# Attention of a two-layer decoder: other places for the first and last rounds of tiles, and every tile turned on TensorE

## The chip, the cores and the metric

The kernel runs on one core of a Trainium2 chip. The metric is the device time of one execution in microseconds (us). The core's engines are TensorE (PE in the profile, PEld for its weight loads), VectorE (DVE), ScalarE (ACT), GpSimd (POOL) and SyncE (SP, which issues most of the transfers). Each engine works through its own queue of instructions in order and waits on semaphores for the others.

## What is computed

Two layers over 512 positions and a width of 1024, in float32, then a final RMSNorm. Each layer runs a gated linear recurrence (RG-LRU) and a sparse attention (NSA) side by side and projects both back. Cut to what matters here:

```python
def hybrid_layer(x, g, w_in, ...):
    h = rmsnorm(x, g)
    z = h @ w_in                       # u, g_lru, q, g_nsa, k/v three times, gates
    u_lru, g_lru, q, g_nsa, kc, vc, ks, vs, kwn, vwn, gate_logits = split(z)
    y_lru = rg_lru(conv(u_lru), ...)
    # 8 heads of 64 in 2 groups; 31 compressed keys; selected and window keys
    o_cmp, p_cmp = cmp_attention(q, compress(kc), compress(vc))
    idx, ok = selection_indices(p_cmp, S)
    o_slc = slc_attention(rope(q), rope(ks), vs, idx, ok)   # softmax(s) @ v
    o_win = win_attention(rope(q), rope(kwn), vwn)          # softmax(s) @ v
    y_nsa = gates[0] * o_cmp + gates[1] * o_slc + gates[2] * o_win
    y = concat([y_lru * silu(g_lru), y_nsa * silu(g_nsa)])
    return x + y @ w_out
```

## The kernel before

**Products in three.** A float32 product is done as three products of split operands (high by high, low by high, high by low; L1637 to L1639). One such triple of 128 by 128 by 512 is called a *piece* here. ScalarE makes the high part of a weight (HI, L987), VectorE the low part (LO, L1238), and VectorE takes a finished product out of PSUM (EV and FE, L1287).

**One list of steps.** The function `schedule` makes one long list of steps, and each engine walks it and carries out the steps that are its own. The order of the list is thus the order of every engine's queue. `attention(l)` writes the part of a layer's attention; the steps ahead of it (the projections called gate, vs and vw, and the first steps of attention) are written in `schedule` itself.

**The steps of attention.** The scores of a unit (one block of 128 queries, one branch and a pair of heads) go through these steps:

- S: TensorE multiplies queries by keys and adds the causal mask (L1717, L1725). A step of scores fills two PSUM banks, s_ps0 and s_ps1 or z_ps1 and t_ps1, in turn.
- MX and EX: VectorE takes the row minimum (L1525), ScalarE the exponentials (L1165), two halves of a step apart (each half four exponentials in the first steps).
- CS1 and CS2: the same softmax for the compressed keys, over all heads at once: VectorE finds the minimum and subtracts it (L1506, L1507), ScalarE takes one exponential (L1146), VectorE sums, inverts, multiplies by the gate and the row's mask (L1511 to L1516), and multiplies (L1518).
- T: TensorE turns a tile of probabilities by four 128 by 128 transposes (L1740 for a tile of probabilities, P; L1745 for one of compressed probabilities, C), and ScalarE copies it out of PSUM (L1174). The step B turns the coefficients (the inverse sums times gates, which K makes on VectorE), L1750, and ScalarE copies them too (L1183).
- D and DX: the first tile of each of the sets 3 to 12 (the set `FAR`, ten tiles per layer) is not turned on TensorE. VectorE turns it in 32 by 32 blocks (L1534), and four transfers of 64 KB on SP's queue put the blocks in place (L876).
- W: TensorE weighs the values with the turned probabilities (L1778). O: VectorE scales and adds the result.

**Twelve sets.** `SETS` cuts the tiles of a layer into twelve sets of three or four (the later ones hold one C tile or four P tiles). For each set the loop of `attention` writes: the turns with pieces between them, then the next two steps of scores with their minima and exponentials, then W. While ScalarE and VectorE work on one set, TensorE works on the turns and products of another. The pieces that fill the gaps between turns are the projections gn0 to gn3 (eight pieces each) and the output projection of the LRU half (OL0 to OL3); what is left of them follows behind the last set. `PIECES` says how many pieces stand between a set's turns and how many behind its W. At most three turns stand ahead of the scores; a fourth stands behind them, just ahead of W.

**PSUM banks.** In sets 1 to 10 all turned tiles go through one bank, t_ps0, and the last two sets use three banks. The pieces inside attention all use one bank, z_ps0, from a point on that the class of the plan fixes (`free = 1`).

**Around the change.** The first step of scores stands in `schedule` among the pieces of vw, the second stands in `attention` behind gn0's eight pieces; CS2 stands behind the exponentials of the second step. Y, YH and YL make and split the gated attention output of a block of 128 rows (L1574, L1102, L1433) within the sets 6, 8 and 10.

Of the kernel before, what the change touches and what calls it, by code (L numbers as in the profile page):

```python
# [29 lines left out]
D_MODEL, SEQ, DEPTH = 1024, 512, 2  # L30
# [24 lines left out]
PIECES = (((8, 4),) + ((4, 0),) * 9 + ((2, 0), (0, 0)), ((8, 4), (4, 4)) + ((4, 0),) * 10)  # L55
COEFS_AT = ((), ((0, 0),), ((0, 1),), ((1, 0),), ((1, 1),), (), ((2, 0),), (), ((2, 1),), (), ((3, 0),), ((3, 1),), ())
SPREAD_AT = ((), ((0, 0),), ((0, 1),), ((1, 0),), ((1, 1),), (), ((2, 0),), (), ((2, 1),), (), ((3, 0),), (), ((3, 1),))
# [68 lines left out]
FAR = {tiles[0] for tiles in SETS[2:]}  # L126
# [3 lines left out]
def attention(l):  # L130
# [46 lines left out]
    def exps(step, half):  # L177
        return ("EX", step, half)
# [9 lines left out]
    step = steps.pop(0)  # L188
# [11 lines left out]
    for n, tiles in enumerate(SETS, 1):  # L200
        before, behind = PIECES[l][n - 1]
        near = [("T", key) for key in tiles if key not in FAR]
        turns = near[:3]
        turns += [("T", ("B", *group)) for group in SPREAD_AT[n] if n > 1]
        rest = near[3:]
        if n == 2:
            turns[2:] = turns[:1:-1]
        gaps = max(1, len(turns) - 1)
        share = [before * (gaps - at) // gaps - before * (gaps - at - 1) // gaps for at in range(gaps)] + [0]
        share = share[:len(turns)]  # L210
        for at, turn in enumerate(turns):
            add(turn)
            if at == 0:
                if late:
                    add(late)
                add(*(("O", *group) for group in ended(n - 1) if group not in COEFS_AT[n]))
                add(*(("K", *group) for group in COEFS_AT[n]))
            if at == 1:
                add(*tanhs)
                if n < len(SETS) and SETS[n][0] in FAR:  # L220
                    add(("D", SETS[n][0]))
                add(*silus)
# [22 lines left out]
        if n == 1:  # L245
            add(*(("T", ("B", *group)) for group in SPREAD_AT[n]))
        fill(behind)
        lows = 0
# [14 lines left out]
def schedule():  # L263
    s = []
    for l in range(DEPTH):
# [63 lines left out]
        first = score_steps()[0]  # L329
        add(("LO",), ("GAFF",))  # L330
        z("vw", (("TURN", "vs"), ("TURNE", "vs"), ("S", first), ("MX", first, 0), ("MX", first, 1), ("EX", first, 0), ("EX", first, 1)))
# [26 lines left out]
class Plan:  # L358


    def __init__(self, sched):
# [5 lines left out]
        for st in sched:  # L367
# [3 lines left out]
            if k == "ZP" and st[3] == 0:  # L371
                self.split.append(("Z", *st[1:3]))
                self.use(self.z, ("Z", *st[1:3]), "dve", 3)
# [6 lines left out]
            elif k == "TURN" and st[2] == LAST:  # L380
# [70 lines left out]
        for key in self.turns:  # L451
            place = [tiles.index(key[1:]) for tiles in SETS[-2:] if key[1:] in tiles]
            self.turn_bank.append(place[0] - 1 if place else 0)
            earlier = [n for n, bank in enumerate(self.turn_bank[:-1]) if bank == self.turn_bank[-1]]
            self.bank_turns.append(earlier[-1] if earlier else -1)
# [33 lines left out]
    @staticmethod  # L489
    def use(uses, key, who, banks):  # L490

        def last(bank):
            return max((n for n, u in enumerate(uses) if u[2] == bank), default=-1)
        bank = min(range(banks), key=last)
        uses.append((key, who, bank, last(bank)))
# [7 lines left out]
def hybrid_trunk(nc, x, norm_g, w_in, conv_w, conv_b, lru_wa, lru_ba, lru_wi, lru_bi, lru_lambda,  # L503
# [10 lines left out]
    with ctx:  # L514
# [243 lines left out]
        def _(sync):  # L758
# [99 lines left out]
            for at, st in enumerate(sched):  # L858
                kind = st[0]
                if kind == "CS2" and st[1] == DEPTH - 1:  # L860
# [343 lines left out]
        def _(dve):  # L1204
# [162 lines left out]
            for st in sched:  # L1367
# [140 lines left out]
                elif kind == "CS2":  # L1508
                    l = st[1]
# [8 lines left out]
                    dve.tensor_tensor(sc3, sc3, spread(rsc), ALU.mult).then_inc(cs_ok, 1)  # L1518
# [427 lines left out]
```

## Time and profile before

| What | Value |
|---|---|
| Three runs | 556.56 us median (556.08 to 559.33) |
| Profiled execution | 558.27 us, of which the span is 556.5 us |
| TensorE busy | 532.4 us, 96% of the span |
| Weight loads (beside TensorE) | 395.2 us, 71% |
| VectorE busy | 382.8 us, 69% |
| ScalarE busy | 310.7 us, 56% |
| GpSimd busy | 47.2 us, 8% |
| Transfers | 55.17 MB |

The span is the time from the first to the last instruction of the profiled execution. An engine's share of it says how much of the span it worked; matmuls are pipelined, so TensorE's busy time counts overlapping rows once, and a row's start is more exact than its end. In a row of a timeline the brackets give the idle time of the engine just before the instruction and the instruction or transfer that ended it. PEclk is the clock that TensorE was granted, as a share of its full 2.4 GHz. The first attention stretch (layer 0) lies at about 131 to 256 us, the second (layer 1) at about 402 to 528 us.

### The profile page before, as it was taken

What the parts mean: (1) busy time and instruction counts of PE and PEld (TensorE: products, weight loads), DVE (VectorE), ACT (ScalarE), POOL (GpSimd) and SP (SyncE); (2) the same over time, 40 slices, a digit from 0 to 9 for tenths busy, and PEclk for the clock granted to TensorE, in tenths of its full rate; (3) what the DMA queues carried; (4) which work ended last, traced back from release to release, by engine and by line L of the source; (5) the groups of instructions that cost most, each with busy time, mean ns of one, the idle gap of its engine ahead of it and who ended that gap; (6) DMA issues with size and microseconds to landing.
All of it is one profiled execution on the core that took longest, in us unless ns stands there. A gap on an engine that the chain in (4) does not pass through costs nothing.

```text
span 556.5 us, 8583 instructions
## 1 busy us (share of the span) xinstructions
PE 532.4 (96%) x3087; PEld 395.2 (71%) x3087; DVE 382.8 (69%) x622; ACT 310.7 (56%) x623; POOL 47.2 (8%) x88
## 2 busy tenths in 40 slices
PE   8999999999888999998999999999997899999995
PEld 7767867878665666666887687778775577666784
DVE  3596996789656577764656679668976757686542
ACT  5756743736565666662643683553565566666522
POOL 4101101120000000000430110012100000000000
PEclk9999999999997999998999999999999999999999
DMA  9776394455212123220423656635532122210113
GB/s 265 203 208 171 94 210 83 96 116 141 76 39 58 34 63 77 66 68 19 113 77 97 184 133 160 119 96 119 128 115 69 40 61 56 61 38 20 39 39 114
DMA packets 103578, 55.17 MB, mean 99 GB/s; under 512 B 42208, under 2 KB 101744, under 8 KB 103536
## 3 DMA queue, kind: packets, MB, share of 16 engines
q1 hardware_dynamic: 100384, 50.15, 36.0%
q0 software_dynamic: 1536, 3.15, 2.3%
q10 hardware_dynamic: 1616, 1.32, 0.8%
q8 instruction: 25, 0.41, 0.3%
q14 instruction: 17, 0.14, 0.1%
HBM read 44.12 MB, written 2.10 MB: 83 GB/s over the span
## 4 chain that ended last, share of the span: by engine, by line
PE 42%; DVE 5%; issue 3%; ACT 3%; DMA 1%; SPq 1%; POOL 0%; POOLq 0%; DVEq 0%; ACTq 0%
PE z_ps L1637 7%; PE z_ps L1639 7%; PE z_ps L1638 7%; PE o_ps L1637 2%; PE a_ps L1778 2%; PE o_ps L1639 2%; PE o_ps L1638 2%; PE s_ps L1717 2%; PE t_ps L1740 2%; ACT probs L1165 1%; PE o_ps L1778 1%; DVE mn L1525 1%; PE z_ps L1673 1%; PE z_ps L1671 1%; PE z_ps L1672 1%
## 5 line engine op out<-in xcount | busy, mean ns | idle before, releaser
L1637 PE MATMUL z_ps<-h_hi,w_hi 128*128 128x512 f32 x248 | 102.3, 412 | 0.5 <-DVE E L1287 0.5
L1638 PE MATMUL z_ps<-h_lo,w_hi 128*128 128x512 f32 x248 | 97.5, 393 | 0.0
L1639 PE MATMUL z_ps<-h_hi,w_lo 128*128 128x512 f32 x248 | 97.5, 393 | 0.0
L987 ACT ACTIVATE w_hi<-stage 128x1024 fp32r<-128x1024 f32 x54 | 57.0, 1056 | 58.3 <-PE z_ps L1639 32.9
L1238 DVE TENSOR_TENSOR w_lo<-stage,w_hi 128x1024 fp32r<-128x1024 f32 x54 | 65.9, 1221 | 6.8 <-ACT w_hi L987 6.1
L1174 ACT ACTIVATE probsT<-t_ps 128x512 f32<-128x512 f32 (+1 forms) x68 | 40.5, 595 | 43.5 <-PE t_ps L1740 31.4
L1637 PEld LDWEIGHTS z_ps<-h_hi,w_hi 128*128 128x128 f32 x248 | 47.1, 190 | 14.2 <-issue 4.5
L1639 PEld LDWEIGHTS z_ps<-h_hi,w_lo 128*128 128x128 f32 x248 | 47.0, 189 | 10.5
L1638 PEld LDWEIGHTS z_ps<-h_lo,w_hi 128*128 128x128 f32 x248 | 47.1, 190 | 8.4 <-issue 0.2
L1525 DVE TENSOR_REDUCE mn<-s_ps 128x1 f32<-128x384 f32 (+3 forms) x44 | 26.2, 638 | 32.7 <-PE s_ps L1725 32.6
L1165 ACT ACTIVATE probs<-s_ps,mn 128x128 f32<-128x128 f32 (+3 forms) x64 | 33.1, 526 | 16.9 <-DVE mn L1525 16.7
L1637 PE MATMUL o_ps<-h_hi,w_hi 128*128 128x512 f32 x104 | 42.2, 405 | 0.0
L1639 PE MATMUL o_ps<-h_hi,w_lo 128*128 128x512 f32 x104 | 40.6, 390 | 0.0
L1638 PE MATMUL o_ps<-h_lo,w_hi 128*128 128x512 f32 x104 | 40.6, 390 | 0.0
L968 POOL DMA_DIRECT2D swp<-E x48 | 24.1, 508 | 177.4 <-DVE E L1284 103.5
L1740 PEld LDWEIGHTS t_ps<-ident,probs 128*128 128x128 f32 x208 | 24.2, 143 | 18.1 <-issue 8.8
L1740 PE MATMUL t_ps<-ident,probs 128*128 128x128 f32 x208 | 33.8, 286 | 3.4 <-ACT probsT L1174 3.4
L1534 DVE STREAM_TRANSPOSE swp<-probs 128x512 f32<-128x512 f32 x20 | 22.0, 1100 | 14.1 <-ACT probs L1165 11.4
L1637 PE MATMUL z_ps<-y_hi,w_hi 128*128 128x512 f32 x64 | 28.7, 448 | 0.0
L1778 PE MATMUL o_ps<-probsT,v_sb 128*64 128x256 f32 x208 | 26.6, 386 | 0.0
L1639 PE MATMUL z_ps<-y_hi,w_lo 128*128 128x512 f32 x64 | 25.5, 398 | 0.0
L1638 PE MATMUL z_ps<-y_lo,w_hi 128*128 128x512 f32 x64 | 25.3, 395 | 0.0
(266 smaller groups left out, 1053.1 us busy)
## 6 DMA issues: line engine op xcount, KB each, us to landing
stage<-in_w_in SPq DMA_DIRECT2D x27, 512.0 KB, 4.1
stage<-in_w_in SPq DMA_DIRECT2D x34, 256.0 KB, 3.9
probsT<-swp SPq DMA_DIRECT2D x80, 64.0 KB, 2.1
stage<-in_cmp_k_w SPq DMA_DIRECT2D x8, 512.0 KB, 4.0
stage<-in_cmp_v_w SPq DMA_DIRECT2D x8, 512.0 KB, 4.4
stage<-in_w_out SPq DMA_DIRECT2D x8, 512.0 KB, 3.4
stage<-in_w_out SPq DMA_DIRECT2D x16, 256.0 KB, 3.9
swp<-E POOLq DMA_DIRECT2D x48, 64.0 KB, 2.3
```

Of the source, the lines that this page charges most:

```text
L968: pool.dma_start(swp[32 * a:32 * a + 32, n % N_SWP, :], e_slot((l, name))[32 * (a ^ 1):32 * (a ^ 1) + 32, :]).then_inc(swapped[n % N_SWP], 16)
L987: act.activation(split_into(n)[0], stage_of(key), ACT.Copy).then_inc(hi_split, 1)
L1165: act.activation(probs[:, 4 * pair + 2 * g + r, c0:c0 + W], scored(m, g)[:, at * W:(at + 1) * W], ACT.Exp, scale=-1.0, bias=mn[:, m % 2, g ...
L1174: act.activation(slot_of(key)[0:rows, :], turn_bank(n)[0:rows, :], ACT.Copy).then_inc(pt_act, 1)
L1238: dve.tensor_tensor(lo, stage_of(plan.split[n]), hi.bitcast(F32), ALU.subtract).then_inc(lo_dve, 1)
L1525: dve.tensor_reduce(mn[:, m % 2, g, 0:many], scored(m, g)[:, 0:many * W].rearrange("p (h w) -> p h w", h=many), AX.X, ALU.min).then_inc(mi ...
L1534: dve.transpose(swp[:, f % N_SWP, :].rearrange("p (c h a) -> p c h a", c=4, h=4), probs[:, 4 * pair:4 * pair + 4, c0:c0 + P].rearrange("p ...
L1637: pe.matmul(bank, w_hi[:, slot, at:at + P], x_hi, start=first, stop=False)
L1638: pe.matmul(bank, w_hi[:, slot, at:at + P], x_lo, start=False, stop=False)
L1639: ins = pe.matmul(bank, w_lo[:, slot, at:at + P], x_hi, start=False, stop=last)
L1740: ins = pe.transpose(bank[:, j * P:(j + 1) * P], probs[:, 4 * pair + j, c0:c0 + P], ident[:, :])
L1778: ins = pe.matmul(o_bank(l, i, b)[g * HD:(g + 1) * HD, pair * N_PAIR_COL:(pair + 1) * N_PAIR_COL], v, turned, start=first, stop=last, skip ...
```

## The change

`PIECES` now holds one number per set instead of two, the pieces between the turns; none stand behind W:

```diff
-PIECES = (((8, 4),) + ((4, 0),) * 9 + ((2, 0), (0, 0)), ((8, 4), (4, 4)) + ((4, 0),) * 10)
+PIECES = ((8, 8) + (4,) * 8 + (2, 0), (8, 8, 8) + (4,) * 9)
-SPREAD_AT = (...)
-FAR = {tiles[0] for tiles in SETS[2:]}
+FAR = set()
```

With `FAR` empty, no tile goes through the block transposition and the transfers: 20 of L1534 and 80 of L876 go, and 20 turns with 20 copies come.

The second step of scores, with its minima and exponentials, moves out of `attention` into `schedule`, directly behind the first. CS2 is cut in two: its sums and factors stand ahead of gn0's eviction, and the product behind ScalarE's splits:

```diff
-    steps = score_steps()[1:]
+    steps = score_steps()[2:]
...
-    step = steps.pop(0)
     fill(2)
     add(("TURN", LAST), ("TURNE", LAST))
     fill(N_START - 2)
-    add(("S", step))
+    add(("CS2", 0))
     close()
-    add(("MX", step, 0), ("MX", step, 1))
     split("HI")
-    add(exps(step, 0), exps(step, 1), *tanhs, ("CS2",), *silus)
+    add(("CS2", 1), *tanhs, *silus)
     split("LO")
```

All turns of a set stand ahead of the scores. The coefficients' turns (B) stand among them in sets 1, 2 and the last but one, and otherwise behind the scores, between the exponentials:

```diff
-        before, behind = PIECES[l][n - 1]
-        near = [("T", key) for key in tiles if key not in FAR]
-        turns = near[:3]
-        turns += [("T", ("B", *group)) for group in SPREAD_AT[n] if n > 1]
-        rest = near[3:]
-        if n == 2:
-            turns[2:] = turns[:1:-1]
+        before = PIECES[l][n - 1]
+        turns = [("T", key) for key in tiles if key not in FAR]
+        coefs = [("T", ("B", *group)) for group in COEFS_AT[n]]
+        if n in (1, 2, len(SETS) - 1):
+            turns += coefs
+            coefs = []
+            if n == 2:
+                turns[2:] = [turns[-1], *turns[2:-1]]
...
-            add(("S", b), ("MX", b, 0), ("MX", b, 1), exps(a, 0), exps(a, 1), exps(b, 0))
+            add(("S", b), ("MX", b, 0), ("MX", b, 1), exps(a, 0), exps(a, 1), *coefs, exps(b, 0))
...
-        add(*rest, *(("W", key) for key in tiles))
+        add(*(("W", key) for key in tiles))
```

In `schedule`, the steps around vw, and the banks that the projections are given:

```diff
-        z("vw", (("TURN", "vs"), ("TURNE", "vs"), ("S", first), ("MX", first, 0), ("MX", first, 1), ("EX", first, 0), ("EX", first, 1)))
+        z("vw", (("TURN", "vs"), ("TURNE", "vs"), ("S", first), ("MX", first, 0), ("MX", first, 1), ("S", second), ("MX", second, 0), ("MX", second, 1),
+                 *(("EX", step, half) for step in (first, second) for half in range(2))))
...
-                self.use(self.z, ("Z", *st[1:3]), "dve", 3)
+                self.use(self.z, ("Z", *st[1:3]), "dve", 3, {"gate": 1, "vs": 0, LAST: 2}.get(st[2]))
```

On VectorE, at the first round of layer 0, the order is as follows before (E<-z_ps0 is the eviction of vw, E<-z_ps1 that of gn0, the rows on cmpb the compressed softmax):

```order
L1525 TENSOR_REDUCE mn<-s_ps1 128x4
L1287 TENSOR_TENSOR E<-z_ps0,rstd 128x512
L1506 TENSOR_REDUCE mnc<-cmpb 128x32
L1507 TENSOR_TENSOR cmpb<-cmpb,mnc 128x992
L1238 TENSOR_TENSOR w_lo<-stage,w_hi 128x1024
L1287 TENSOR_TENSOR E<-z_ps1,rstd 128x512
L1525 TENSOR_REDUCE mn<-z_ps1 128x4
L1525 TENSOR_REDUCE mn<-t_ps1 128x4
L1511 TENSOR_REDUCE rsc<-cmpb 128x32
```

and with the change, where vw is in o_ps0 and gn0 in z_ps0 (line numbers here and below are those of the changed file):

```order
L1522 TENSOR_REDUCE mn<-s_ps1 128x4
L1522 TENSOR_REDUCE mn<-z_ps1 128x4
L1522 TENSOR_REDUCE mn<-t_ps1 128x4
L1282 TENSOR_TENSOR E<-o_ps0,rstd 128x512
L1501 TENSOR_REDUCE mnc<-cmpb 128x32
L1502 TENSOR_TENSOR cmpb<-cmpb,mnc 128x992
L1233 TENSOR_TENSOR w_lo<-stage,w_hi 128x1024
L1509 TENSOR_REDUCE rsc<-cmpb 128x32
L1510 RECIPROCAL rsc<-rsc 128x32
L1513 TENSOR_TENSOR rsc<-rsc,gates 128x32
L1514 TENSOR_TENSOR rsc<-rsc,row_ok 128x32
L1282 TENSOR_TENSOR E<-z_ps0,rstd 128x512
```

The minima of the second step moved ahead of vw's eviction, and the sums and factors of the compressed softmax moved ahead of gn0's.

On TensorE, at set 6 of layer 0, the turns (L1740, L1745, L1750) stand as follows before, ahead of the scores (L1717):

```order
L1740 MATMUL t_ps0<-ident,probs 128x128 x4
L1637 MATMUL z_ps0<-y_hi,w_hi 128x512
L1638 MATMUL z_ps0<-y_lo,w_hi 128x512
L1639 MATMUL z_ps0<-y_hi,w_lo 128x512
L1745 MATMUL t_ps0<-ident,cmpb 31x128 x4
L1637 MATMUL z_ps0<-y_hi,w_hi 128x512
L1638 MATMUL z_ps0<-y_lo,w_hi 128x512
L1639 MATMUL z_ps0<-y_hi,w_lo 128x512
L1750 MATMUL t_ps0<-ident,probsT 128x128 x4
L1717 MATMUL s_ps0<-k_st,q_st 128x384
```

and with the change:

```order
L1737 MATMUL t_ps0<-ident,probs 128x128 x4
L1634 MATMUL z_ps0<-y_hi,w_hi 128x512
L1635 MATMUL z_ps0<-y_lo,w_hi 128x512
L1636 MATMUL z_ps0<-y_hi,w_lo 128x512
L1742 MATMUL t_ps0<-ident,cmpb 31x128 x4
L1714 MATMUL s_ps0<-k_st,q_st 128x384
```

The coefficients' turn is no longer there. It stands behind the same set's scores now, between their mask (L1722) and W (L1775):

```order
L1722 MATMUL z_ps1<-causal_b,ident_b 128x64
L1722 MATMUL t_ps1<-causal_b,ident_b 128x64
L1747 MATMUL t_ps0<-ident,probsT 128x128 x4
L1775 MATMUL o_ps0<-probsT,v_sb 64x256 x6
L1775 MATMUL a_ps0<-probsT,vc_sb 64x256 x2
L1737 MATMUL t_ps0<-ident,probs 128x128 x4
```

In the version before, W followed the mask directly at this place.

## Rows read from the trace of the kernel before

**Rows 1.** The page: span, busy time of each engine, a costly group.

```profile
span 556.5 us, 8583 instructions
...
PE 532.4 (96%) x3087; PEld 395.2 (71%) x3087; DVE 382.8 (69%) x622; ACT 310.7 (56%) x623; POOL 47.2 (8%) x88
...
L1534 DVE STREAM_TRANSPOSE swp<-probs 128x512 f32<-128x512 f32 x20 | 22.0, 1100 | 14.1 <-ACT probs L1165 11.4
```

**Rows 2.** Timeline of TensorE, layer 0: start, us, what [idle before, what ended it].

```profile
142.46 0.38 PE L1717 MATMUL z_ps<-k_st,q_st 64*128 64x256 f32 x1 [0.78 <-DVE E L1287]
...
148.83 0.66 PE L1740 MATMUL t_ps<-ident,probs 128*128 128x128 f32 x4 [1.70 <-ACT probsT L1174]
...
158.21 0.65 PE L1778 MATMUL a_ps<-probsT,v_sb 128*64 128x256 f32 x4 [1.48 <-ACT probsT L1174]
...
253.11 2.88 PE L1778 MATMUL a_ps<-probsT,v_sb 128*64 128x256 f32 x16 [2.02 <-DMA probsT<-swp]
```

**Rows 3.** Timeline of TensorE, layer 1.

```profile
418.91 0.66 PE L1740 MATMUL t_ps<-ident,probs 128*128 128x128 f32 x4 [1.72 <-ACT probsT L1174]
```

**Rows 4.** Timelines of TensorE and ScalarE: turns, pieces and copies, layer 0, set 4.

```profile
185.57 0.58 ACT L1165 ACTIVATE probs<-t_ps,mn 128x384 f32<-128x384 f32 x1
...
186.26 0.60 PE L1740 MATMUL t_ps<-ident,probs 128*128 128x128 f32 x4
...
186.61 0.48 PE L1637 MATMUL z_ps<-h_hi,w_hi 128*128 128x512 f32 x1
...
186.89 0.60 ACT L1174 ACTIVATE probsT<-t_ps 128x512 f32<-128x512 f32 x1 [0.66 <-PE t_ps L1740]
186.93 0.39 PE L1638 MATMUL z_ps<-h_lo,w_hi 128*128 128x512 f32 x1
...
187.16 0.40 PE L1639 MATMUL z_ps<-h_hi,w_lo 128*128 128x512 f32 x1
...
187.55 0.66 PE L1740 MATMUL t_ps<-ident,probs 128*128 128x128 f32 x4
```

**Rows 5.** Stretches: length, busy of PE, PEld, DVE, ACT, POOL, PEclk, DMA, GB/s.

```profile
200.00:240.00 40.00, 38.94 (x279) 26.25 (x277) 29.55 (x50) 26.34 (x60) 0.00 (x0) 1.00 0.25 60
172.60:179.00 6.40, 6.39 (x21) 4.72 (x22) 3.13 (x7) 2.29 (x7) 0.00 (x0) 0.51 0.43 105
254.00:257.50 3.50, 3.50 (x14) 2.01 (x11) 1.38 (x2) 0.00 (x0) 0.00 (x0) 0.52 0.02 5
```

**Rows 6.** Timelines of VectorE and TensorE in layer 0, set 8.

```profile
219.75 1.10 DVE L1534 STREAM_TRANSPOSE swp<-probs 128x512 f32<-128x512 f32 x1 [0.85 <-DMA probsT<-swp]
...
222.62 0.66 PE L1750 MATMUL t_ps<-ident,probsT 128*128 128x128 f32 x4 [0.37 <-ACT probsT L1174]
```

**Rows 7.** Timeline of TensorE, layer 0, a turn directly ahead of W.

```profile
154.62 0.66 PE L1740 MATMUL t_ps<-ident,probs 128*128 128x128 f32 x4
155.21 0.65 PE L1778 MATMUL o_ps<-probsT,v_sb 128*64 128x256 f32 x4
```

**Rows 8.** Timelines of ScalarE, VectorE and TensorE, first round of layer 0.

```profile
135.26 0.36 ACT L1165 ACTIVATE probs<-s_ps,mn 128x128 f32<-128x128 f32 x1
...
137.31 1.09 ACT L987 ACTIVATE w_hi<-stage 128x1024 fp32r<-128x1024 f32 x1
...
138.86 1.22 DVE L1238 TENSOR_TENSOR w_lo<-stage,w_hi 128x1024 fp32r<-128x1024 f32 x1
...
141.29 0.39 PE L1639 MATMUL z_ps<-h_hi,w_lo 128*128 128x512 f32 x1
...
141.72 0.69 DVE L1287 TENSOR_TENSOR E<-z_ps,rstd 128x512 f32<-128x512 f32 x1 [1.64 <-PE z_ps L1639]
...
143.72 0.65 PE L1740 MATMUL t_ps<-ident,probs 128*128 128x128 f32 x4
...
145.09 1.18 DVE L1511 TENSOR_REDUCE rsc<-cmpb 128x32 f32<-128x992 f32 x1
...
147.16 1.19 DVE L1518 TENSOR_TENSOR cmpb<-cmpb,rsc 128x992 f32<-128x992 f32 x1
```

More of the change, by code:

```diff
@@ L54 @@
 N_START = KT
-PIECES = (((8, 4),) + ((4, 0),) * 9 + ((2, 0), (0, 0)), ((8, 4), (4, 4)) + ((4, 0),) * 10)
+PIECES = ((8, 8) + (4,) * 8 + (2, 0), (8, 8, 8) + (4,) * 9)
 COEFS_AT = ((), ((0, 0),), ((0, 1),), ((1, 0),), ((1, 1),), (), ((2, 0),), (), ((2, 1),), (), ((3, 0),), ((3, 1),), ())
-SPREAD_AT = ((), ((0, 0),), ((0, 1),), ((1, 0),), ((1, 1),), (), ((2, 0),), (), ((2, 1),), (), ((3, 0),), (), ((3, 1),))
 GATED_AT = {6: 0, 8: 1, 10: 2}
@@ L200, in attention @@
     for n, tiles in enumerate(SETS, 1):
-        before, behind = PIECES[l][n - 1]
-        near = [("T", key) for key in tiles if key not in FAR]
-        turns = near[:3]
-        turns += [("T", ("B", *group)) for group in SPREAD_AT[n] if n > 1]
-        rest = near[3:]
-        if n == 2:
-            turns[2:] = turns[:1:-1]
+        before = PIECES[l][n - 1]
[6 more added lines that the diff above has]
+                turns[2:] = [turns[-1], *turns[2:-1]]
         gaps = max(1, len(turns) - 1)
         share = [before * (gaps - at) // gaps - before * (gaps - at - 1) // gaps for at in range(gaps)] + [0]
-        share = share[:len(turns)]
         for at, turn in enumerate(turns):
@@ L244, in attention @@
         add(*(("LO",) for _ in range(lows)))
[L245 to L248, printed above, removed]
     i = TT - 1
@@ L328, in schedule @@
         add(("TURN", "gate"), ("TURNE", "gate"), ("EV", "vs"), ("ROPE", "q3"), ("RHI", "q3"), ("YL", 3), ("LOW", "q3"))
-        first = score_steps()[0]
+        first, second = score_steps()[:2]
         add(("LO",), ("GAFF",))
-        z("vw", (("TURN", "vs"), ("TURNE", "vs"), ("S", first), ("MX", first, 0), ("MX", first, 1), ("EX", first, 0), ("EX", first, 1)))
+        z("vw", (("TURN", "vs"), ("TURNE", "vs"), ("S", first), ("MX", first, 0), ("MX", first, 1), ("S", second), ("MX", second, 0), ("MX", second, 1),
+                 *(("EX", step, half) for step in (first, second) for half in range(2))))
         add(("EV", "vw"), ("CS1",), ("LO",))
@@ L379, in __init__ @@
                     self.use(self.z, ("ON", st[1], 2 * st[2] + mm), "out", 2)
-            elif k == "TURN" and st[2] == LAST:
+            elif k == "S" and st[2] == score_steps()[1]:
                 free, self.z_before[st[1]] = 1, max(n for n, used in enumerate(self.z) if used[2] == 1)
@@ L451, in __init__ @@
         for key in self.turns:
-            place = [tiles.index(key[1:]) for tiles in SETS[-2:] if key[1:] in tiles]
-            self.turn_bank.append(place[0] - 1 if place else 0)
+            place = [tiles.index(key[1:]) - (tiles[0] in FAR) for tiles in SETS[-2:] if key[1:] in tiles]
+            self.turn_bank.append(place[0] % 3 if place else 0)
             earlier = [n for n, bank in enumerate(self.turn_bank[:-1]) if bank == self.turn_bank[-1]]
@@ L489, in use @@
     @staticmethod
-    def use(uses, key, who, banks):
+    def use(uses, key, who, banks, bank=None):
         def last(bank):
             return max((n for n, u in enumerate(uses) if u[2] == bank), default=-1)
-        bank = min(range(banks), key=last)
+        if bank is None:
+            bank = min(range(banks), key=last)
         uses.append((key, who, bank, last(bank)))
@@ L859, in _ @@
                 kind = st[0]
-                if kind == "CS2" and st[1] == DEPTH - 1:
+                if st == ("CS2", DEPTH - 1, 0):
                     sync.wait_ge(rot_ok, len(plan.rope))
@@ L1508, in _ @@
                 elif kind == "CS2":
-                    l = st[1]
+                    _, l, last = st
+                    if last:
+                        dve.tensor_tensor(sc3, sc3, spread(rsc), ALU.mult).then_inc(cs_ok, 1)
+                        continue
                     dve.wait_ge(cs_exp, l + 1)
@@ L1517, in _ @@
                                            row_ok[:, :].rearrange("p (i a) -> p i a", a=1).to_broadcast([P, TT, 8]), ALU.mult))
-                    dve.tensor_tensor(sc3, sc3, spread(rsc), ALU.mult).then_inc(cs_ok, 1)
                 elif kind == "MX":
```

## The prediction, made before the change was timed

> **What bounds the kernel now.** I read the busy table of the page first, then the stretches, then TensorE's own timeline through the two attention stretches (about 131 to 256 us and 402 to 528 us). TensorE is busy for 532.4 of 556.5 us [rows 1], so it is the bound, and a change helps only by taking waits or work off it. Where it waits in attention is seen in its timeline: in layer 0 five long waits, 0.78, 1.70, 1.48, 1.51 and 2.02 us (the fourth is like the third and is not shown) [rows 2]; in layer 1 three of the same pattern, 1.72, 1.49 and 1.51 us (the first is shown) [rows 3]. A matmul of a piece lasts 0.39 us but the next starts 0.23 us after it [rows 4], so its last 0.16 us is busy time that a wait adds too, except where smaller matmuls stood ahead (the first and the last); measured between starts the eight cost 0.85 + 1.86 + 1.66 + 1.67 + 2.07 and 1.88 + 1.66 + 1.68 = 13.3 us. Two of them are followed by a spell at 1.2 GHz instead of 2.4: the granted clock is 0.51 over 6.4 us and 0.52 over 3.5 us [rows 5].
>
> **What goes.** (a) First round: step 2 of the scores stood behind gn0, so ScalarE did its eight exponentials ahead of the first turned tile, and the next T waited: 0.85 + 1.86 in layer 0, 1.88 in layer 1. With S2 ahead of the second half of vw this is gone: 4.6 us. (b) In sets 1 and 2 the last T stood behind the scores and its eviction behind six exponentials, so W waited; now all T stand ahead of S: 1.66 + 1.67 + 1.66 + 1.68 = 6.7 us. (c) The wait for the transfers of the block-transposed tile in layer 0's last set: 2.1 us. (d) The two low-clock spells: 6.4 x 0.49 + 3.5 x 0.48 = 4.8 us, since the waits they follow go. (e) In sets 6, 8 and 10 of both layers B waits for ScalarE, which waits for Y on VectorE, which stands behind the block transposition (1.10 us, itself 0.85 us late for a buffer) [rows 6]. Six such waits, 0.34, 0.37 (shown), 0.35, 0.29, 0.55 and 0.66: 2.6 us; with the transposition gone Y is almost 2 us earlier and T4, which now stands there, should wait for none of it. (f) Set 2 and layer 1's set 3 get more pieces between T's: six short waits of 0.16 us, 1.0 us. Sum 21.8 us.
>
> **What comes.** (g) Twenty tiles more are turned, 80 transposes. Between pieces a T costs 186.93 - 186.26 - 0.23 = 0.44 us [rows 4]: 8.8 us. The bounds are 0.35 (186.26 to 186.61, the start of the next piece) and 0.66 us, the longest duration of a T there: 7.0 to 13.2 us; I take 0.44 because it is the shift of the following matmul itself. (h) Five B's per layer move behind S2: there T to W takes 0.59 us [rows 7] instead of 0.44: 1.5 us. (i) All T of sets 1 to 10 share one bank, so a T can start only when ScalarE has copied the one before: 186.26 T, 186.89 copy; 187.16 would be followed at 187.39, yet T comes at 187.55 [rows 4]. The hand-over is thus about 1.29 us, and one piece between two T's fills 1.13. Sets 5, 7 and 9 get four T's with 2, 1, 1 pieces between (before: three with 2, 2): two waits of 0.16 each, six sets, 1.9 us. Layer 0's set 11 now has T4 and B back to back on that bank: 1.29 - 0.44 = 0.85; layer 1's has a piece between: 0.16. Together 2.9 us. (j) The first round gets a new wait. All F pieces of attention use the one bank z_ps0, so gn1 can start only when VectorE has evicted gn0, and only one T stands between. From the trace's times: the first eight exponentials end at 137.31, where ScalarE's split starts (six of them in the 2.05 us from 135.26, 0.34 each); the second eight now follow, 8 x 0.34 = 2.7 us, to 140.05; ScalarE's split takes 1.09 us, to 141.1; VectorE's split (1.22 us) waits for it and ends at 142.3; the softmax sums and factors (145.09 to 147.16, so 2.07 us) end at 144.4; only then comes the eviction of gn0, 0.7 us: 145.1 [rows 8]. TensorE is done with gn0 at 141.29 + 0.23, plus 1.26 us for the second S that now lies ahead (142.46 to 143.72) [rows 2, 8], so 142.8; with one T it stands at 143.2. Wait: 1.9 us per layer, 3.8 us. Bounds: 0.5 us if the eviction came first, 0.69 us more if it were queued behind the product with the factors as well. Sum of what comes: 8.8 + 1.5 + 2.9 + 3.8 = 17.0 us.
>
> VectorE's 20 block transpositions (22 us) [rows 1] and SP's 80 transfers go, ScalarE gets 20 copies of 0.60 us [rows 4], 0.6 us per set of 7 to 9 us. None of this counts by itself: ScalarE is busy for about two thirds of these stretches, and the cover of (i) is exactly that it is idle before a copy (0.66 us before the one at 186.89). Were that cover gone, each hand-over would grow. The weight loads lose a neighbour on SP's queue, but no long wait of TensorE in these stretches ends on a weight load, so I count nothing. The moved banks (vw in o_ps, vs and gn0 in z_ps0) are free well ahead of use.
>
> **Sum.** 17.0 - 21.8 = -4.8 us. The sum is made on the profiled execution, 558.27 us, and gives 553.5. The median of the three runs is 556.56, 1.7 us less. If that difference lies in the profiling, the change gives 551.8; if in how much low clock an execution had, the new time, which has none, stays at 553.5. I say **553.0 us**, 0.6% faster.
>
> **Rivals.** *The clock falls again* (chance 0.15). Seven waits of 1.5 us and more stand in the rows, and two were followed by 1.2 GHz; the 1.70 us wait at 148.83, which is like the new one at its place, was not. If a spell follows (j) in one or both layers, 1.7 to 3.1 us each come back: 555 to 559 us, still within 1%. The Trainium skill, "TensorE: Matmul & The Clock Gate", section "A second HAM failure mode: psum-queue depth-cycling", holds that many short idles while the engine cycles through PSUM banks can make the clock swing; here the sets with two short waits each ran at 1.00 between 200 and 240 us [rows 5], so the trace does not bear it out for waits of this size.
>
> *The new waits are not there* (0.18). ScalarE and VectorE are relieved of the transposition's chain, and the eviction of gn0 or the hand-overs may be quicker than I trace. Without (i) or with (j) at its lower bound, 2.8 to 2.9 us less: 550.1; with both 547.3. Either is faster by over 1%. Against: (j) is an order written into VectorE's queue, and the 1.29 us hand-over is seen in nearly every set.
>
> *The hand-over becomes the bound* (0.12, the other side). If in each of the 32 gaps with one piece (two in each of sets 3 to 10, both layers) ScalarE puts one exponential (0.58 us) [rows 4] ahead of the copy, the gap is 1.29 + 0.58 us and the change costs 32 x 0.58 = 18.6 us more: 572 us, 2.7% slower. It decides (slower by over 1%) from 9 / 32 = 0.28 us per gap. For it: one more copy per set, and B's copy now sits between the exponentials. Against: that exponential stands after T1 by the order, where two pieces lie between, and ScalarE sat idle 0.66 us before the next copy. The Trainium skill, "Perfetto Trace Analysis", section "Optimizing Tensor Performance", wants independent groups rotated through several PSUM banks so that eviction overlaps the next group. The change puts more on one bank, against that rule; the trace agrees that one bank costs 0.16 us where one piece separates two T's, and shows no more.
>
> **How the numbers follow.** The forecast has 0.55, low clock again 0.15, no new waits 0.18, hand-over as bound 0.12. The range is 548.5 to 559.0: below it lies half of the no-waits case, above it the hand-over case. A measurement of this kernel tells about 1% from no change (5.6 us): faster means under 551.0, slower over 562.1. Faster: 0.18 and 0.10 of the forecast's own spread (552 less a microsecond or so), 0.28; slower 0.12; the rest, 0.60, within 1%. The likeliest case's own range is 550.5 to 555.5.
>
> **What would show it.** In the new profile: no wait for a transfer in attention; T at 0.44 us in 20 more places; a wait of about 1.9 us on the first piece of gn1, ended by VectorE's eviction, once per layer; none at W in sets 1 and 2; 0.16 us at T3 and T4 of sets 5, 7, 9, and about 0.85 at B of layer 0's set 11; granted clock 1.00 from 131 us to the end of attention in both layers. I am wrong if T to T is longer than 1.3 us in most sets, if a copy stands behind an exponential, if gn1 waits for something else, or if the clock falls without a long wait ahead of it.

## The result, and the profile after

The change brought half a per cent: 555.34 us, the median of 20 runs (553.47 to 558.22), against 558.10 us before (20 runs, 554.32 to 563.67). The ratio is 0.995, with a 95% interval from 0.993 to 0.997. The profiled execution took 555.5 us, its span is 553.7.

The page of the changed kernel, its span and busy table; they answer to [rows 1]:

```profile
span 553.7 us, 8656 instructions
...
PE 539.4 (97%) x3167; PEld 401.9 (73%) x3167; DVE 361.7 (65%) x602; ACT 320.1 (58%) x643; POOL 46.8 (8%) x88
```

TensorE carries out 80 matmuls more and is busy 7.0 us longer, in a span that is 2.8 us shorter. The waits that the prediction named went. Here are all its waits over 0.3 us from the first round of layer 0 to the end of layer 1's attention (timeline of TensorE: start, us, what, then in brackets the idle time before it and what ended it), with the turn that stands ahead of the first:

```profile
142.31 0.60 PE L1737 MATMUL t_ps<-ident,probs 128*128 128x128 f32 x4
145.02 0.52 PE L1634 MATMUL z_ps<-h_hi,w_hi 128*128 128x512 f32 x1 [2.12 <-DVE E L1282]
...
246.55 0.66 PE L1747 MATMUL t_ps<-ident,probsT 128*128 128x128 f32 x4 [0.69 <-ACT probsT L1169]
...
412.76 0.47 PE L1634 MATMUL z_ps<-h_hi,w_hi 128*128 128x512 f32 x1 [2.08 <-DVE E L1282]
```

The eight long waits of [rows 2, 3] are gone, and so are the six behind Y [rows 6]. What is left is the new wait of gn1's first piece in each layer, ended by VectorE's eviction of gn0, and the coefficients' turn of layer 0's set 11. VectorE's timeline at that place in layer 0 (the split, the sums and the factors of the compressed softmax, then the eviction):

```profile
140.97 1.23 DVE L1233 TENSOR_TENSOR w_lo<-stage,w_hi 128x1024 fp32r<-128x1024 f32 x1 [1.25 <-ACT w_hi L982]
142.12 1.18 DVE L1509 TENSOR_REDUCE rsc<-cmpb 128x32 f32<-128x992 f32 x1
...
143.96 0.19 DVE L1514 TENSOR_TENSOR rsc<-rsc,row_ok 128x32 f32<-128x32 f32 x1
144.19 0.69 DVE L1282 TENSOR_TENSOR E<-z_ps,rstd 128x512 f32<-128x512 f32 x1
```

It is the order that the prediction traced: the eviction starts at 144.19, though gn0 was done by 142.6. The clock answers to [rows 5]; the columns are stretch, length, busy time of PE, PEld, DVE, ACT and POOL, granted clock, DMA share and GB/s:

```profile
145.00:148.45 3.45, 3.43 (x11) 2.83 (x12) 3.38 (x6) 1.03 (x2) 0.00 (x0) 0.54 0.03 9
200.00:240.00 40.00, 40.00 (x295) 26.12 (x292) 22.60 (x40) 26.70 (x58) 0.00 (x0) 1.00 0.10 27
250.00:253.00 3.00, 3.00 (x26) 1.96 (x25) 0.00 (x1) 1.77 (x4) 0.00 (x0) 1.00 0.00 0
```

The two spells at 1.2 GHz of [rows 5] are gone, and one came: directly behind the new wait in layer 0.

**Where the 2.8 us are.** I lined up the first matmul of W in each set, before and after, on TensorE's timelines. The shift (after less before, us) grows by the amounts in the last column:

| set | layer 0: before, after | shift | step | layer 1: before, after | shift | step |
|---|---|---|---|---|---|---|
| 1 | 155.20, 156.11 | +0.91 | +0.91 | 425.27, 422.24 | -3.04 | -0.87 |
| 2 | 169.59, 167.85 | -1.74 | -2.64 | 439.68, 433.98 | -5.70 | -2.67 |
| 3 | 182.50, 176.94 | -5.55 | -3.82 | 452.71, 445.42 | -7.28 | -1.58 |
| 4 | 191.00, 186.04 | -4.97 | +0.59 | 461.20, 454.52 | -6.69 | +0.60 |
| 5 | 198.63, 194.49 | -4.14 | +0.83 | 468.83, 462.97 | -5.86 | +0.83 |
| 6 | 207.59, 203.69 | -3.91 | +0.23 | 477.74, 472.16 | -5.58 | +0.28 |
| 7 | 215.72, 212.65 | -3.08 | +0.83 | 485.87, 481.12 | -4.75 | +0.83 |
| 8 | 225.06, 222.20 | -2.87 | +0.21 | 495.40, 490.68 | -4.72 | +0.02 |
| 9 | 233.20, 231.19 | -2.01 | +0.86 | 503.55, 499.67 | -3.88 | +0.85 |
| 10 | 242.41, 240.63 | -1.78 | +0.23 | 513.06, 509.11 | -3.95 | -0.07 |
| 11 | 247.21, 247.14 | -0.07 | +1.71 | 519.17, 516.30 | -2.87 | +1.08 |
| 12 | 253.11, 250.94 | -2.16 | -2.09 | 526.16, 523.30 | -2.86 | +0.01 |

The gain is made in the first three sets, and most of it is given back in the sets 4 to 11; layer 0's set 12 gains 2.09 us again, the wait for the transfers. The clock hides in these steps: 3.4 us of the 3.82 in layer 0's set 3 are the long spell of before, and set 1 contains the spell of the changed kernel. In attention the trace of before has 6.83 and 3.41 us at half clock, the one of after 3.41, and half of each is lost: 3.4 us less. That is more than the 2.8 us by which the span is shorter, so without the clock the changed kernel's profiled execution is 0.6 us longer.

The other executions say the same. The time that an execution loses to low clock is about (1 - granted clock) x span. For the changed kernel that is 2.8 us in the median of 20 executions (0.6 to 4.4), for the one before 4.4 us in the median of the 41 that ran beside the experiments (1.1 to 9.0). What remains is 553.1 and 552.9 us: the half per cent is less time at low clock, and the rest of the change comes out even. About 1 us of each loss costs nothing: in every profile the clock also falls behind TensorE's last matmul (in the one of after that matmul starts at 547.4 us and the clock falls at 551.5), which makes 0.6 to 1.8 us of the loss.

### The profile page after: what moved, and what is told of

Same layout as the page of the kernel before. It is cut to its first block, busy times and chain, and to the rows that moved or that the text cites. A ratio compares the mean times of both kernels' runs of the same rounds, so it can differ in the third digit from the quotient of the medians.

```text
span 553.7 us, 8656 instructions
## 1 busy us (share of the span) xinstructions
PE 539.4 (97%) x3167; PEld 401.9 (73%) x3167; DVE 361.7 (65%) x602; ACT 320.1 (58%) x643; POOL 46.8 (8%) x88
## 4 chain that ended last, share of the span: by engine, by line
PE 69%; DVE 16%; issue 5%; ACT 4%; SPq 4%; DMA 2%; POOL 0%; POOLq 0%; DVEq 0%; ACTq 0%
PE z_ps L1634 10%; PE z_ps L1636 10%; PE z_ps L1635 10%; PE t_ps L1737 7%; PE o_ps L1775 5%; PE a_ps L1775 4%; PE s_ps L1714 3%; PE z_ps L1714 3%; PE o_ps L1634 2%; DVE w_lo L1233 2%; PE o_ps L1636 2%; PE o_ps L1635 2%; ACT probs L1160 2%; PE t_ps L1747 2%; DVE E L1282 2%
## 5 line engine op out<-in xcount | busy, mean ns | idle before, releaser
L1169 ACT ACTIVATE probsT<-t_ps 128x512 f32<-128x512 f32 (+1 forms) x88 | 52.5, 596 | 53.7 <-PE t_ps L1737 42.9
L1737 PEld LDWEIGHTS t_ps<-ident,probs 128*128 128x128 f32 x288 | 32.8, 142 | 21.0 <-ACT probsT L1169 9.4
L1737 PE MATMUL t_ps<-ident,probs 128*128 128x128 f32 x288 | 46.0, 283 | 0.0
L1775 PE MATMUL o_ps<-probsT,v_sb 128*64 128x256 f32 x208 | 26.6, 386 | 0.0
L1634 PEld LDWEIGHTS o_ps<-h_hi,w_hi 128*128 128x128 f32 x104 | 19.5, 188 | 5.9 <-issue 2.0
```

What stands on the lines that cost most here:

```text
L1169: act.activation(slot_of(key)[0:rows, :], turn_bank(n)[0:rows, :], ACT.Copy).then_inc(pt_act, 1)
L1634: pe.matmul(bank, w_hi[:, slot, at:at + P], x_hi, start=first, stop=False)
L1737: ins = pe.transpose(bank[:, j * P:(j + 1) * P], probs[:, 4 * pair + j, c0:c0 + P], ident[:, :])
L1775: ins = pe.matmul(o_bank(l, i, b)[g * HD:(g + 1) * HD, pair * N_PAIR_COL:(pair + 1) * N_PAIR_COL], v, turned, start=first, stop=last, skip ...
```

## The experiments

The theory: the change joins a gain (the first round and the loop) and a loss (every tile on TensorE) of about the same size; the new wait is nothing but VectorE's order; the low clock behind it is that wait's. The rivals: the wait has another cause, the spell comes without it, the transposition on VectorE costs as much as it saves. The runs of before beside these had medians of 557.4 to 558.7 us.

**One pair of steps exchanged**: evict_first.

```diff
-    add(("CS2", 0))
     close()
+    add(("CS2", 0))
```

> The changed kernel with one pair of steps exchanged: VectorE evicts gn0 first and takes the sums and factors of the compressed softmax behind it. Theory (the 2.1 us wait of gn1 in each layer is only the order on VectorE, and the spell at 1.2 GHz behind it in layer 0 comes from that wait): VectorE's split ends at 142.2, gn0 at about 142.5, the eviction takes 0.7, so gn1 starts at about 143.3 in place of 145.0; the wait falls from 2.1 to about 0.5 us in both layers (3.2 us less) and the low clock behind it goes (1.7 us less): 555.3 - 4.9 = 550.4 us, clock 0.999 in nearly every execution. Rival 1 (the wait has another cause, a late split or a late weight): gn1 still waits about 2 us, 555 us. Rival 2 (the spell doesn't hang on the wait): the wait goes and the clock stays at 0.995 in about half of the executions, 552 us.

Measured 550.4 us (550.1 to 551.0), ratio to before 0.987 (0.985 to 0.990). Timelines of VectorE and TensorE at the same place, and of TensorE in layer 1:

```profile
142.86 0.69 DVE L1282 TENSOR_TENSOR E<-z_ps,rstd 128x512 f32<-128x512 f32 x1 [0.32 <-PE z_ps L1636]
...
143.70 0.47 PE L1634 MATMUL z_ps<-h_hi,w_hi 128*128 128x512 f32 x1 [0.44 <-DVE E L1282]
...
408.26 0.47 PE L1634 MATMUL z_ps<-h_hi,w_hi 128*128 128x512 f32 x1 [0.44 <-DVE E L1282]
```

The wait is 0.44 us, and both stretches of attention run at full clock (columns as above):

```profile
131.00:251.00 120.00, 118.88 (x848) 83.18 (x847) 72.94 (x126) 80.16 (x203) 0.00 (x0) 1.00 0.16 45
400.00:522.00 122.00, 121.56 (x843) 85.99 (x842) 73.42 (x125) 81.17 (x201) 0.00 (x0) 1.00 0.12 34
```

The six executions lie at granted clocks of 0.997 and more and lose 1.1 us in the median, in the profile all of it behind the last matmul. Twelve of the twenty of the changed kernel lie at 0.995 or less, and the median loses 2.8. Both parts of the theory hold, and the two rivals fall.

**The block transposition back**: far_back, and far_but_last, which leaves the last set on TensorE.

```diff
-FAR = set()
+FAR = {tiles[0] for tiles in SETS[2:]}      (far_but_last: SETS[2:-1])
```

> The changed kernel with the first tile of sets 3 to 12 turned by VectorE's block transposition and transfers again, everything else placed as in the change. Theory (turning the 20 tiles on TensorE costs 0.44 us each and 0.4 us more in the six sets that then have four turns on one bank, and what the transfers cost was one wait in the last set of layer 0): 555.3 - 8.8 - 2.4, and back come that wait, 2.1 us, and a spell of low clock behind it, 1.7 us: 547.9 us. Rival 1 (with all turns ahead of the scores the transfers land too late, and W waits for them in most sets, some 0.5 us each): about 558 us. Rival 2 (the transposition on VectorE delays Y and the minima as before, so that nothing is gained on balance): 555 us.

> As the run with the block transposition back, but the first tile of the last set is still turned on TensorE in both layers. Theory: 18 turns of 0.44 us and 2.4 us of hand-overs less than the change, and no wait for transfers at the end of layer 0: 555.3 - 7.9 - 2.4 = 545.0 us. Rival (transfers late in most sets): a wait for a transfer ahead of W in many sets, 556 us. If only the last set's transfers were late, this run is 2.9 us faster than the one with all of them back (2.1 and 1.7 less, 0.9 for two turns more).

Measured 540.6 us (539.8 to 542.2) and 541.2 us (540.0 to 542.6), ratios 0.970 (0.967 to 0.973) and 0.971 (0.968 to 0.973). The loss was twice what I had expected (14.8 us in place of 7.4; 13.7 without the clock). In fifteen of the sixteen sets 3 to 10, not in six, W gains 0.81 to 0.87 us on the changed kernel. The sixteenth is layer 1's set 3, whose eight pieces leave two or three in every gap; there it gains 0.47, little more than the turn alone. The timelines show why; the last three turns of layer 0's set 6 with the change, with ScalarE's copies, and then the three turns with the transposition back:

```profile
198.40 0.60 PE L1737 MATMUL t_ps<-ident,probs 128*128 128x128 f32 x4
...
199.03 0.60 ACT L1169 ACTIVATE probsT<-t_ps 128x512 f32<-128x512 f32 x1 [0.66 <-PE t_ps L1737]
...
199.69 0.66 PE L1737 MATMUL t_ps<-ident,probs 128*128 128x128 f32 x4
...
200.38 0.60 ACT L1169 ACTIVATE probsT<-t_ps 128x512 f32<-128x512 f32 x1 [0.23 <-PE t_ps L1737]
...
201.03 0.62 PE L1742 MATMUL t_ps<-ident,cmpb 128*31 128x128 f32 x4
```

```profile
193.43 0.66 PE L1737 MATMUL t_ps<-ident,probs 128*128 128x128 f32 x4
...
195.31 0.60 PE L1737 MATMUL t_ps<-ident,probs 128*128 128x128 f32 x4
...
197.14 0.60 PE L1742 MATMUL t_ps<-ident,cmpb 128*31 128x128 f32 x4
```

With one piece between, the next turn starts 0.06 and 0.05 us after the end of the copy (199.63, 200.98). Two turns are then 1.29 and 1.34 us apart, 0.16 and 0.21 more than a turn and a piece need (0.44 + 0.69). With two pieces between, as with three turns per set, they are 1.83 to 1.88 apart, which is the work itself to within 0.06. Four turns in place of three so cost 0.44 + 0.16 + 0.21 = 0.81 us.

The wait for the transfers in layer 0's last set is 1.37 us here, not 2.0, and no low clock follows it in the profile. By the shifts of W, far_but_last is 0.97 us shorter in layer 0's last set, where the wait is gone, and 0.44 longer in layer 1's, which has only a turn more. The half microsecond that is left doesn't show in the medians, where far_but_last loses 2.4 us to the clock and far_back 1.1: the two are level.

**Both**: evict_far, evict_first and far_but_last together.

> Both edits at once: gn0 evicted ahead of the sums and factors, and the block transposition back in all sets but the last. Theory: the two gains lie in different places and add: 545.0 - 4.9 = 540.1 us, clock 0.999. Rival (VectorE becomes late in the first sets, where the block transposition and the compressed softmax meet): less than the sum, 543 us or more.

Measured 537.1 us (536.1 to 539.7), ratio 0.964 (0.961 to 0.966). The gains add: 541.2 less the 4.9 of evict_first is 536.3. It is 3.6% faster than the kernel before and 3.3% faster than the changed one.

**The loop alone**: loop_alone, the kernel before with the change's loop over the sets, `PIECES` and places of B, but the old first round and the old `FAR`.

```diff
-    turns = near[:3]
-    turns += [("T", ("B", *group)) for group in SPREAD_AT[n] if n > 1]
+    turns = [("T", key) for key in tiles if key not in FAR]
...
-    add(*rest, *(("W", key) for key in tiles))
+    add(*(("W", key) for key in tiles))
```

> The kernel before with one part of the change alone: the loop over the sets (all turns ahead of the scores, the coefficients' turns behind them, the new pieces). The first round and the block-transposed tiles stay as before. Theory (this part is the whole gain): the waits at W in sets 1 and 2 go, 6.7 us, and the spell of low clock behind one of them, 3.2 to 3.4; 1.0 in the set with more pieces; 2.6 of the coefficients' waits behind Y; and each coefficient's turn that leaves the pieces costs 0.59 behind the scores in place of 0.44 and two hand-overs of 0.2, 0.24 less in ten places, 2.4: 557.4 - 15.9 = 541.5 us. Rival (the first round's waits and the loop's depend on each other: with the scores' second step late, the exponentials come late into set 1 and the copies of its turns wait): 547 us or more.

Measured 546.0 us (545.1 to 546.7), ratio 0.980 (0.977 to 0.983): a large gain, 4.5 us less of it than expected, and nearer to the rival. The waits of TensorE in the two first rounds, and the stretches behind them:

```profile
148.76 0.66 PE L1736 MATMUL t_ps<-ident,probs 128*128 128x128 f32 x4 [3.06 <-ACT probsT L1170]
...
411.29 0.66 PE L1736 MATMUL t_ps<-ident,probs 128*128 128x128 f32 x4 [3.09 <-ACT probsT L1170]
```

```profile
149.60:153.00 3.40, 3.40 (x12) 2.71 (x11) 1.19 (x4) 0.83 (x2) 0.00 (x0) 0.50 0.48 143
412.50:415.80 3.30, 3.30 (x11) 2.69 (x10) 0.82 (x4) 0.68 (x2) 0.00 (x0) 0.50 0.47 159
```

This wait was 1.70 and 1.72 us before [rows 2, 3]. Set 1 has eight pieces in both versions, but with five turns in place of three they fill four gaps in place of two: two pieces stand ahead of the second turn, not four. TensorE so comes there 2 x 0.69 = 1.38 us earlier and waits that much longer for the same copy, which stands on ScalarE behind eight exponentials. Both waits are followed by a spell at half clock in the profile, and the executions lose 4.4 us to the clock as before, where I had counted 3.2 to 3.4 us as gone. The longer waits (2 x 1.38) and the clock make some 6 us, 1.5 more than is missing; which of the theory's other terms was too small isn't shown.

**The first round alone**: first_round_alone, the kernel before with the change's steps in `schedule`, CS2 in two and the banks.

```diff
-    steps = score_steps()[1:]
+    steps = score_steps()[2:]
...
-    add(exps(step, 0), exps(step, 1), *tanhs, ("CS2",), *silus)
+    add(("CS2", 1), *tanhs, *silus)
```

> The kernel before with the other part alone: the first round (the second step of scores beside the first, the compressed softmax cut in two, the banks). Loop, pieces and block-transposed tiles as before. Theory: 4.6 us of waits go and gn1's wait of 2.27 us comes in each layer, 4.5 us, with a low-clock spell of 1.7 us behind it in about one of three: 557.4 + 1.0 = 558.4 us, no change that can be told. Rival (the first round's order is what frees the sets 1 and 2): 550 us.

Measured 558.1 us (553.7 to 562.0, 12 runs), ratio 0.999 (0.996 to 1.003): no change, as expected. Its profile has the two waits of gn1 (2.09 us each) in place of the old ones, and W's waits of 1.48 and 1.50 us in sets 1 and 2 as before. So the first round gains nothing by itself, but with the loop it takes away the two waits of 3.1 us: the two parts are worth more together (17 us, as far_back shows) than the sum of each alone (12). Without the clock that is 13.7 against 11.3 us; the rest of the difference is low clock.

**Every tile on TensorE, alone**: before_all_turned, the kernel before with `FAR = set()` and the change's banks for the last two sets.

> The kernel before with the other part alone: every tile turned on TensorE (and on the banks of the change in the last two sets), all else as before, so that the fourth turn of a set stands behind the scores. Theory (a turn costs what its place makes of it: behind the scores its copy stands behind six exponentials and W waits for it): in sets 3 to 10 of both layers 0.59 us for the turn and 1.67 for the wait, 16 times, 36 us; 1.8 us in the last two sets; the wait for the transfers, its spell and the waits behind Y go, 6.4: 557.4 + 31.6 = 589 us. Rival (a turned tile costs 0.83 us wherever it stands): 557.4 + 16.6 - 6.4 = 567.6 us. Rival 2 (0.44 us as in the prediction's term): 560 us.

Measured 585.5 us (585.4 to 586.8), ratio 1.051 (1.047 to 1.055). The same 20 turns cost 28 us here and 14 to 15 in the changed kernel. The fourth turn stands behind the scores there; TensorE and ScalarE at layer 0's set 7 (the turn, the last exponential, the copy, and W of the turned tile):

```profile
220.27 0.62 PE L1745 MATMUL t_ps<-ident,cmpb 128*31 128x128 f32 x4
...
222.14 0.69 ACT L1165 ACTIVATE probs<-z_ps,mn 128x512 f32<-128x512 f32 x1 [0.32 <-DVE mn L1525]
...
222.82 0.57 ACT L1174 ACTIVATE probsT<-t_ps 31x512 f32<-31x512 f32 x1
...
223.44 0.65 PE L1778 MATMUL a_ps<-probsT,vc_sb 31*64 31x256 f32 x4 [1.10 <-ACT probsT L1174]
```

The copy comes 2.5 us after the turn, behind the exponentials, and W waits 1.10 us; in the sixteen sets these waits are 0.77 to 1.25 us, less than the 1.5 that I took from sets 1 and 2 (three exponentials stand ahead of the copy here, and W's other tiles cover part of it). By the shifts of W, sets 3 to 10 cost 10.1 and 12.4 us, 22.5 where I had 33; the last two sets cost more than the 1.8 that I had (3.3 in layer 0, apart from the wait for the transfers that went, and 4.6 in layer 1). The theory's claim, that the place makes the price, holds; of its numbers only the sum was near.

**B among the pieces again**: b_among, evict_far with one condition changed.

```diff
-        if n in (1, 2, len(SETS) - 1):
+        if n:
             turns += coefs
```

> The kernel with gn0 evicted first and nine block-transposed tiles per layer (537.1 us), with one edit: the coefficients' turns stand among the pieces in every set, as before, not behind the scores. Theory (the place behind the scores is the better one, because there no hand-over of the bank and no wait behind Y is paid): ten turns at 0.44 + 2 x 0.2 in place of 0.59, 2.4 us more, and the waits behind Y are back in sets 6, 8 and 10, 2.6 us: 542.1 us. Rival (only the turn's own price counts, 0.44 in place of 0.59): 535.6 us.

Measured 542.2 us (541.6 to 543.4), ratio 0.973 (0.970 to 0.977). W of sets 6, 8 and 10 comes 0.54 to 0.93 us later per set (in layer 0's sets 3 and 4, where no Y is waited for, 0.27), and the waits of [rows 6] are back at the same size:

```profile
213.24 0.66 PE L1747 MATMUL t_ps<-ident,probsT 128*128 128x128 f32 x4 [0.37 <-ACT probsT L1169]
...
493.46 0.66 PE L1747 MATMUL t_ps<-ident,probsT 128*128 128x128 f32 x4 [0.67 <-ACT probsT L1169]
```

The place behind the scores is the better one, though the turn itself costs 0.15 us more there.

**The hand-over alone**: gaps_220 and gaps_400, evict_first with the same pieces spread otherwise within a set.

```diff
+        if 3 <= n <= 10 and before == 4:
+            share = [2, 2, 0, 0]                (gaps_400: [4, 0, 0, 0])
```

> The changed kernel with gn0 evicted first (550.4 us), and in the fifteen sets of three or four turns with four pieces between (sets 3 to 10 of layer 0, 4 to 10 of layer 1) the pieces spread as 2, 2, 0 over the three gaps in place of 2, 1, 1. The work is the same. Theory (the bank's hand-over sets the distance of two turns: 1.29 us at least, while a turn takes 0.44 and a piece 0.69): a gap of two pieces lasts 1.82, of one 1.29 to 1.34 with 0.2 us of it waiting, of none 1.29 with 0.85 waiting; per set 0.85 in place of 0.39: 15 x 0.46 = 6.9, so 557.3 us. Rival (a turn costs 0.83 us by its own work, no hand-over): 550.4 us.

> As the run with 2, 2, 0, but the four pieces all in the first gap, 4, 0, 0. Theory: two gaps of 1.29 us with 0.85 waiting each, 1.70 in place of 0.39 per set: 15 x 1.31 = 19.7 us, 570.1 us; in sets 6, 8 and 10 more than that, since ScalarE's share of Y then stands ahead of the third turn's copy (0.6 us each, six times at most: up to 573.7). Rival (no hand-over): 550.4 us.

Measured 558.0 us (557.4 to 558.3) and 571.2 us (571.0 to 571.7), where evict_first took 550.4; the theory had 557.3 and 570.1 to 573.7. TensorE's turns in layer 0's set 6 with 2, 2, 0:

```profile
194.93 0.66 PE L1739 MATMUL t_ps<-ident,probs 128*128 128x128 f32 x4
196.81 0.60 PE L1739 MATMUL t_ps<-ident,probs 128*128 128x128 f32 x4
198.64 0.60 PE L1739 MATMUL t_ps<-ident,probs 128*128 128x128 f32 x4
199.92 0.62 PE L1744 MATMUL t_ps<-ident,cmpb 128*31 128x128 f32 x4 [0.69 <-ACT probsT L1171]
```

Without any piece two turns are still 1.28 us apart. The distance is set by the bank and its copy, not by the turn's own work.

No run gives the turns of sets 3 to 10 more banks. What more banks do is seen in the changed kernel itself, whose last two sets turn through three (t_ps0, s_ps0, s_ps1). Layer 1's set 11 has one piece in each gap, and B comes last, on t_ps0 like the turn ahead of it:

```profile
512.18 0.60 PE L1737 MATMUL s_ps<-ident,probs 128*128 128x128 f32 x4
...
513.31 0.60 PE L1737 MATMUL s_ps<-ident,probs 128*128 128x128 f32 x4
...
514.43 0.60 PE L1737 MATMUL t_ps<-ident,probs 128*128 128x128 f32 x4
...
515.72 0.66 PE L1747 MATMUL t_ps<-ident,probsT 128*128 128x128 f32 x4
```

From bank to bank the distances are 1.13 and 1.12 us, a turn and a piece without any hand-over; on the same bank it is 1.29 again.

## Why the prediction was right, and where a size was off

The time lay in the range, the sign was right, and the two large sums cancel as forecast: 17 us of work and waits were to go and 17 to come, and without the clock the kernels measure 552.9 us before and 553.1 after. The gain of 4.8 us was to be all clock, and that part came only in part. The measured 555.3 us lies at the upper end of the likeliest case's own range (550.5 to 555.5) and within that of the rival *the clock falls again* (555 to 559), and the profile is the rival's. Point by point, with the letters of the prediction:

- **(a), (b), (c)** right: each of the waits named is gone from the timeline. far_back shows (c) for less than I took: with the new order the transfers are 1.37 us late, not 2.0.
- **(e)** right in the sum, wrong in the cause. The six waits are gone, but not because the transposition is: far_back has it again and has none of these waits, and b_among, where B stands among the pieces, has them back. The place of B is what removes them.
- **(g), (h), (i)** right: in sets 5, 7 and 9 the forecast was 0.44 + 0.32 = 0.76 us, and the table has 0.83 to 0.86, because the second of the two hand-overs is 0.21, not 0.16. In sets 6, 8 and 10 it was 0.59 less the wait behind Y: 0.25, 0.22, 0.24 and 0.30, 0.04, -0.07; the table has 0.23, 0.21, 0.23 and 0.28, 0.02, -0.07. In sets 11 and 12 it was 0.44 + 0.85 + 0.44 - 2.07 = -0.34 and 1.04 us; the table has -0.38 and 1.09. One of my own signs of being wrong, turns more than 1.3 us apart in most sets, did come, by 0.04 us: the last gap between the turns of fifteen sets is 1.34 or 1.35.
- **(j)** right in its place and its cause, short in size: from 142.31 + 0.44 to 145.02 are 2.27 us, and in layer 1 2.24, where I had 1.9. The eviction ended at 144.9, 0.2 us earlier than I traced, but TensorE stood ready at 142.75, not at 143.2.
- **(d)** is the step that failed: "The two low-clock spells: 6.4 x 0.49 + 3.5 x 0.48 = 4.8 us, since the waits they follow go". They went, but the new wait of (j), 2.12 and 2.08 us, is longer than the two that they followed (1.51 and 2.02), and one spell came behind it in the profile. My rival for this had a chance of 0.15 only, on the ground that one wait of 1.70 us had no spell behind it. The runs show that this was too low: of the eight waits of 2.1 us in the profiles of after, far_back, far_but_last and first_round_alone three were followed by 3.41 us at half clock, and so were both of 3.1 us in loop_alone; and twelve of the changed kernel's twenty executions have a granted clock as low as its profile's (0.995) or lower. The forecast for the profiled execution, 553.5, plus 1.7 for the spell is 555.2; it took 555.5.

The rival of a bank that becomes the bound did not come about, since a gap lasted 1.29 to 1.34 us and no exponential stood ahead of a copy; but the runs show how near the place is. The price of the hand-over in all gaps with one piece, 0.16 and 0.21 us, is about 6 us over both layers, and with no piece in a gap it is 0.85 each. (Such gaps are 30, not the 32 of that rival, since layer 1's set 3 has eight pieces. The first wait of (a) is 142.46 - 141.29 - 0.23 = 0.94 us, not 0.85, since the last matmul of a piece stands ahead of it. Neither matters to the sum.) The rule of the Trainium skill that stands here ("Perfetto Trace Analysis", section "Optimizing Tensor Performance": independent groups should rotate through several PSUM banks, so that the copy of one overlaps the next) is borne out by the rows under *The hand-over alone*: layer 1's set 11, on three banks, pays nothing where one bank costs 0.16 to 0.21 us.

What I had not seen was how much of the gain the change gave away. Setting everything that belongs to the 20 tiles against each other, the prediction had 8.8 + 2.9 for them and 2.1 + 2.6 + 1.7 against, so about 5 us; far_back shows 14 to 15. I had measured the fourth turn against the kernel before, where sets 3, 4, 6, 8 and 10 held three turns and B, with the hand-overs and the waits behind Y. Once B stands behind the scores these are gone without it; the fourth turn then takes B's place among the pieces and brings the hand-overs back. The sum was right because the two errors are one: what I booked to the transposition belongs to the place of B.

## What to carry to other kernels

When a change joins several edits, price each against the kernel with all the others in it, not only against the one before: an edit that seems paid for by the waits it removes may be taking credit for what its neighbour removes. Where turns share a PSUM bank, the distance between two of them is at least the turn, the copy and the two signals (1.29 us here); count the work that stands between, and put a turn that nobody waits for soon where no other follows it. And where a queue is reordered, look for the one instruction that another engine waits for, and put it first: exchanging two lines was worth 5 us here, 3.3 of them wait and 1.7 clock.

## What the runs showed of the hardware

In these runs the clock fell behind a few long waits of TensorE, and never behind many short ones. In gaps_220 sixteen and in gaps_400 thirty-one waits of 0.69 us stand in attention, and the granted clock of every execution was 0.997 or more. Five kernels (these two, evict_first, evict_far and b_among) have no wait of 1 us or more in their profiles once the first matmuls have started, and none of their 32 executions was below 0.996. In before_all_turned sixteen waits of 0.77 to 1.25 us brought no spell, and the two spells of its profile stand behind waits of 1.51 and 1.50 us; stretches of it, two around the spells and one behind them:

```profile
172.50:176.50 4.00, 4.00 (x17) 2.97 (x18) 1.93 (x5) 1.51 (x5) 0.00 (x0) 0.65 0.51 131
452.60:457.00 4.40, 4.40 (x14) 3.20 (x15) 2.00 (x6) 0.00 (x0) 0.00 (x0) 0.61 0.48 119
457.00:570.00 113.00, 103.03 (x708) 72.30 (x707) 53.34 (x93) 61.17 (x137) 1.30 (x2) 1.00 0.06 15
```

Over all twelve profiles, three of the twelve waits of 1.48 to 1.51 us were followed by a spell at 1.2 GHz, none of the four of 1.69 to 1.72 us, four of the ten of 2.02 to 2.12 us, both of 3.1 us, and neither of the two of 1.4 us. So a wait of 1.5 to 2.1 us is followed by a spell at times and at times not, and a forecast can only give it a chance. The executions of one kernel differ likewise: those of the changed kernel lie at granted clocks of 0.998 and more (eight), 0.995 (ten) and 0.992 (two), about one spell apart. The Trainium skill ("TensorE: Matmul & The Clock Gate", section "A second HAM failure mode: psum-queue depth-cycling") tells of a kernel whose clock swung because of many short idles between groups; that doesn't show here, where many short idles left the clock at its upper level.
